# A hybrid encoder step on eight cores: the network's hidden rows packed to 272 columns, and one output-projection tile's products placed between the last head's units

## The chip, the cores and the metric

The kernel runs on 8 cores of one Trainium2 chip, all with the same program on their own share of the data. Four engines of a core matter here: TensorE (PE, products into PSUM), VectorE (DVE), ScalarE (ACT) and GpSimd (POOL); SyncE (SP) issues the transfers. The metric is device microseconds of the slowest core, median of several executions. The profile is one execution; its rows give times from the start of a core's span.

## The reference

One layer for a prompt of 2048 tokens and 8 decoding rows of 16 tokens, in fp32:

```
z = x @ w_in                      -> q latent, kv latent, rotary key, pooling channels
A = chunk-causal attention, 8 heads x 64      B = causal pooling mixer, 4 groups x 128
x1 = LayerNorm(alpha * x + concat(A, B) @ w_o)
up = x1 @ w_up;   c = up[t-2] * w_dw[0] + up[t-1] * w_dw[1] + up[t] * w_dw[2] + b_dw
a, b = split(c)
x2 = LayerNorm(alpha * x1 + (silu(a) * b) @ w_down + sigmoid(x1 @ w_pg) * (p @ w_pe))
```

Model width 1024, hidden width 2816 (22 tiles of 128). The convolution needs the two rows of `up` ahead of each chunk.

## The kernel before

**Columns.** A core owns four chunks of 64 prompt tokens (`GROUPS` x `CHUNK`) and one decoding row of 16 (`NEW`). Features lie on partitions and tokens on columns. Ahead of each chunk stand two halo tokens, so a slot has 66 columns and the whole `NT` = 4 x 66 + 16 = 280. `own` picks the 256 own prompt columns out of the 264, `back` the same shifted by one or two columns. Products run in fp32r with the operands split into a high and a low part: `product` issues three matmuls (lines 89 to 91), high x high, low x high, high x low.

**Three programs follow one another.** `tokens` makes latents, queries and pooling; `attend` makes keys, values and the heads; `network` the rest. `network` writes the instruction streams of all engines by hand; semaphores alone order them.

**Attention** loops over `UNITS`: 8 heads with 8 units (`PER_HEAD`), unit i of a head covering one to five key tiles. At step i TensorE issues `scores(i)` (lines 1221 to 1223) and `values(i - LAG)` with `LAG` = 3 (lines 1237 to 1239). ScalarE takes the exponent and its high half, GpSimd its low half (line 1004). Head 7 has steps 56 to 63; the values of its last unit come at step 66. `spread_inverse` (line 1247) spreads a finished head's inverse sum; head 5's stands at step 56, head 7's at step 72. Then VectorE scales, ScalarE takes the high half of the mix (line 1076) and GpSimd the low half (line 1011, semaphore `mix_lo`).

**w_o.** `network` gives `attend` a function `beside` for each engine, which is called at the end of every step. The eight output tiles of `w_o` are `mixed_tile(n, ks)`: for each k of `ks` one `product` into the tile's bank, the banks of attention being taken over in order (`out_bank`, `wait_free`). The order of the k is `O_ORDER`: pooling (4 to 7) first, then heads 0 to 5 (k = 0, 1, 2), and k = 3, heads 6 and 7, last. At step 67 TensorE's `beside` issues 7 of 8 k of the first `O_EARLY` = 3 tiles; behind the last head's mix the main loop issues their last k, then `first_total(0)` (line 1801), then the other tiles.

**Weights.** `STREAM` lists all weight pieces. SP brings piece n into one of four buffers, ScalarE makes its high half (line 1572), VectorE (pieces in `LOW_BY_DVE`, line 1672) or GpSimd (line 1493) the low half; a buffer is free again when the tile of piece n - 4 is done. The first four pieces are prepared beside the last two heads, tile 0's low half at step 54.

**The residual and LayerNorm.** VectorE adds tile by tile (line 1762), subtracts a pivot that `first_total` provides (`less_pivot`, line 1680) and gathers the sum (line 1685); ScalarE squares, GpSimd gathers the squares; `totals` (lines 1807, 1810) sums over partitions. VectorE's list is in the order n = 0 to 11: low half of piece n if it is VectorE's, residual of tile n - 2, pivot of tile n - 3; so the low half of piece 4 stands behind the first `less_pivot`.

**ConvFFN.** For each of 44 up tiles TensorE issues 8 products, ScalarE evacuates with the third tap (`rows`), VectorE adds the other taps (`convolve`); per pair ScalarE applies Silu, VectorE multiplies (`gates`), ScalarE and GpSimd split the result into `h_hi` and `h_lo`. The down stage runs 8 output tiles of 22 products (528 matmuls); VectorE adds each to `emb` (line 1787). The second LayerNorm and the output end the program.

Of the kernel before, what the change touches and what calls it, by code (L numbers as in the profile page):

```python
# [42 lines left out]
SLOT = HALO + CHUNK  # L43
PQ = GROUPS * SLOT
NT = PQ + NEW
EXT = HIST + SLOT
XT = GROUPS * EXT + NEW
KV = LORA + ROPE
# [1287 lines left out]
EARLY_LOW = (6 * PER_HEAD + 6, 7 * PER_HEAD + 2, len(UNITS) + 2)  # L1336

O_ORDER = (4, 5, 6, 7, 0, 1, 2, 3)
O_EARLY = 3


def network(nc, g, keep, mixh, first, left, base, ctx):
    if True:
# [10 lines left out]
        x_hi, x_lo = sb("x_hi", [P, KD, NT], F32R), sb("x_lo", [P, KD, NT], F32R)  # L1354
        pe_raw = sb("pe_raw", [P, 2, NT])
        pe_hi, pe_lo = sb("pe_hi", [P, 2, NT], F32R), sb("pe_lo", [P, 2, NT], F32R)
        h_hi, h_lo = sb("h_hi", [P, FT, NT], F32R), sb("h_lo", [P, FT, NT], F32R)
        rstd = sb("rstd", [P, NT])
        sig = sb("sig", [P, 2, NT])
        cv, h = sb("cv", [P, 4, NT]), sb("h", [P, NT])  # L1360
        hist, tails = sb("hist", [P, 2 * FT, 2]), sb("tails", [P, 2, 2 * FT, 2])
        seed = sb("seed", [P, 2 * FT, NEW])
        taps, gained = sb("taps", [P, 2 * FT, 4]), sb("gained", [P, 2 * FT, 2])
# [45 lines left out]
        def out_bank(kind, i):  # L1409
            return banks[(FIRST_TILE[kind] + i) % BANKS_F]  # L1410
# [24 lines left out]
        def own(ap):  # L1435

            return ap[:, 0:PQ].rearrange("p (s t) -> p s t", t=SLOT)[:, :, HALO:SLOT]

        def back(ap, by):

# [125 lines left out]
        def _(act):  # L1566
# [38 lines left out]
            def rows(j):  # L1605

                ps = out_bank("up", j)
                act.wait_ge(upped, j + 1)
                if j >= 4:
                    act.wait_ge(gate, j // 2 - 1)  # L1610
                act.activation(cv[:, j % 4, 0:PQ], ps[:, 0:PQ], ACT.Identity, scale=taps[:, j, 2:3], bias=taps[:, j, 3:4])
                ends = ps[:, PQ - 2:PQ - 2 + 2 * NEW].rearrange("p (w t) -> p w t", t=NEW)[:, :, 0:2]
                act.activation(tails[:, :, j, :], ends, ACT.Copy).then_inc(evac, 1)

            def activated(f):
                act.wait_ge(conv, 2 * f + 1)
                act.activation(cv[:, 2 * f % 4, :], cv[:, 2 * f % 4, :], ACT.Silu).then_inc(silu, 1)

            def product_high(f):
                act.wait_ge(gate, f + 1)  # L1620
# [45 lines left out]
        def _(dve):  # L1666
# [41 lines left out]
            def convolve(j):  # L1708

                ps = out_bank("up", j)  # L1710
                c = cv[:, j % 4, :]
                dve.wait_ge(evac, j + 1)
                if j == 0:
                    dve.wait_ge(seed_step, 4)
                dve.scalar_tensor_tensor(c[:, PQ:NT], ps[:, PQ:NT], taps[:, j, 2:3], seed[:, j, :], ALU.mult, ALU.add).then_inc(seeded, 1)
                for i, by in enumerate((1, 2)):
                    tap = taps[:, j, 2 - by:3 - by]
                    if i:
                        dve.wait_ge(tapped, j + 1)
                    dve.scalar_tensor_tensor(own(c), back(ps, by), tap, own(c), ALU.mult, ALU.add)  # L1720
                    if i == 0:
                        dve.wait_ge(seeded, j + 1)
                    op = dve.scalar_tensor_tensor(c[:, PQ + by:NT], ps[:, PQ:NT - by], tap, c[:, PQ + by:NT], ALU.mult, ALU.add)
                    op.then_inc((tapped, conv)[i], 1)

            def gates(f):
                dve.wait_ge(silu, f + 1)
                dve.wait_ge(conv, 2 * f + 2)
                if f:
                    dve.wait_ge(hlo, f)  # L1730
                dve.tensor_tensor(h[:, :], cv[:, 2 * f % 4, :], cv[:, 2 * f % 4 + 1, :], ALU.mult).then_inc(gate, 1)

            def weigh(m):

# [37 lines left out]
            for n in range(12, NW + 3):  # L1772
                weight(n)
                m = n - 3 - FIRST_PIECE["g"]
                if 0 <= m < KD:
                    weigh(m)
                j = n - 3 - FIRST_PIECE["up"]
                if 0 <= j < 2 * FT:
                    convolve(j)
                    if j % 2:  # L1780
                        gates(j // 2)
                i = n - 2 - FIRST_PIECE["down"]
                if 0 <= i < 2 * KD and i % 2:
                    m = i // 2
                    dve.wait_ge(downed, i + 1)
                    dve.wait_ge(summed_y, m + 1)
                    dve.tensor_tensor(r[:, m, :], out_bank("down", m)[:, 0:NT], emb[:, m, :], ALU.add).then_inc(added, 1)
                if n >= 12 and finished(n, 3):
                    less_pivot(*finished(n, 3))
            normalise(1)  # L1790
# [5 lines left out]
        def _(pe):  # L1796
# [23 lines left out]
                    mm.then_inc(mixed, 1)  # L1820

            def beside(pe, i):
                if i == len(UNITS) + LAG:
                    for n in range(O_EARLY):
                        wait_low(pe, n)
                        wait_free(pe, "o", n)
                        mixed_tile(n, O_ORDER[:-1])
# [4 lines left out]
            for n in range(NW):  # L1832
# [21 lines left out]
                elif kind == "down":  # L1854
# [3 lines left out]
                    for k in range(FT // 2):  # L1858
                        f = part * FT // 2 + k
                        if m == 0:  # L1860
                            pe.wait_ge(hlo, f + 1)
                        mm = product(pe, out_bank(kind, m)[:, 0:NT], (hi[:, k, :], lo[:, k, :]), (h_hi[:, f, :], h_lo[:, f, :]),
                                     f == 0, f == FT - 1)
                    mm.then_inc(downed, 1)
                    if i == 2:
# [216 lines left out]
```

## Time and profile before

| | |
|---|---|
| time, median of 3 runs | 605.02 us (604.55 to 607.26) |
| time of the profiled execution | 606.84 us |
| span of its slowest core (core 6) | 605.3 us |
| spans of the other cores | 593.1 to 603.7 us |
| TensorE busy | 547.1 us, 90% |
| VectorE, ScalarE, GpSimd busy | 399.2, 337.0 and 279.0 us |

Rows tell of core 6 unless another core is named. Busy time counts work on the engine, not waiting; "PEclk" is the share of TensorE's full clock that was granted. In a row of the timeline stand the start, the duration, engine, line, operation, tile written and tiles read, shape, count, and in brackets the idle time ahead of it with what ended it. A product's duration holds its latency too: products overlap, so the spacing of their starts is what one costs.

### The profile page before, as it was taken

The numbers are of one execution on the slowest core, as the hardware profiler recorded it, in microseconds if no ns is written. First come the engines' busy times: TensorE is split into PE (matmuls) and PEld (weight loads), VectorE is DVE, ScalarE is ACT, GpSimd is POOL, SyncE is SP. The second block draws the span as 40 slices with busy tenths as digits, with TensorE's granted clock in tenths as the row PEclk, the third lists the DMA queues.
The fourth block names the chain that finished last, engine by engine and source line by source line (L and its number), as shares of the span: only waits on it lengthen the run. The fifth ranks groups of instructions, "written<-read, shape, count | busy, mean of one in ns | idle before, by whom it ended". The sixth has DMA issues, their size and how long they took to land.

```text
span 605.3 us, 12633 instructions; the slowest of 8 cores (593.1 to 605.3 us)
## 1 busy us (share of the span) xinstructions
PE 547.1 (90%) x3877; PEld 514.1 (85%) x3877; DVE 399.2 (66%) x763; ACT 337.0 (56%) x674; POOL 279.0 (46%) x226
## 2 busy tenths in 40 slices
PE   3998869899999999999989779999999999999980
PEld 3997769897778888888979669999999999999970
DVE  3499989767657667475118797878787788532315
ACT  4556666755487676666314683566656666543312
POOL 0220330011044545355337789676666666765713
PEclk9999998999999999897589879999999999999995
DMA  7775626500000000043024324555555546554102
GB/s 204 214 212 162 103 67 193 181 2 0 2 2 1 2 2 2 1 168 134 14 69 141 105 74 146 200 180 165 180 175 173 160 151 232 193 192 144 55 1 76
DMA packets 24052, 67.72 MB, mean 112 GB/s; under 512 B 6706, under 2 KB 9099, under 8 KB 23851
## 3 DMA queue, kind: packets, MB, share of 16 engines
q1 hardware_dynamic: 23668, 66.63, 35.5%
q8 instruction: 33, 0.54, 0.3%
q10 hardware_dynamic: 320, 0.30, 0.2%
q14 instruction: 31, 0.25, 0.1%
HBM read 65.30 MB, written 1.61 MB: 111 GB/s over the span
## 4 chain that ended last, share of the span: by engine, by line
PE 73%; DVE 10%; issue 7%; ACT 5%; DMA 3%; POOL 2%; DVEq 0%; SPq 0%; ACTq 0%; POOLq 0%
PE at_s L89 5%; PE at_m L89 5%; PE at_s L91 5%; PE at_s L90 5%; PE at_m L91 4%; PE at_m L90 4%; PE at_k L89 4%; PE at_k L90 4%; PE at_k L91 4%; PE at_o L89 3%; PE at_o L90 3%; PE at_o L91 3%; PE tk_b L89 3%; PE tk_b L91 3%; PE tk_b L90 2%
## 5 line engine op out<-in xcount | busy, mean ns | idle before, releaser
L1493 POOL TENSOR_TENSOR ff_w_lo<-ff_raw,ff_w_hi 128x1024 fp32r<-128x1024 f32 (+1 forms) x50 | 132.6, 2657 | 37.5 <-ACT ff_w_hi L1572 37.4
L1572 ACT ACTIVATE ff_w_hi<-ff_raw 128x1024 fp32r<-128x1024 f32 (+1 forms) x78 | 87.1, 1118 | 24.0 <-PE at_m L91 9.8
L1004 POOL TENSOR_TENSOR at_p_lo<-at_p,at_p_hi 128x264 fp32r<-128x264 f32 x64 | 58.1, 912 | 83.8 <-ACT at_p_hi L1058 80.5
L89 PE MATMUL tk_b<-keys_keys,tk_ring_hi 128*128 128x288 f32 (+2 forms) x184 | 57.8, 314 | 16.3 <-DVE tk_ring_lo L517 11.0
L91 PE MATMUL tk_b<-keys_keys,tk_ring_hi 128*128 128x288 f32 (+2 forms) x184 | 56.3, 306 | 0.0
L90 PE MATMUL tk_b<-keys_keys,tk_ring_lo 128*128 128x288 f32 (+2 forms) x184 | 56.3, 306 | 0.0
L89 PEld LDWEIGHTS tk_b<-keys_keys,tk_ring_hi 128*128 128x128 f32 x184 | 35.7, 194 | 18.7 <-issue 18.4
L1093 DVE TENSOR_REDUCE at_nm<-at_m 100x1 f32<-100x512 f32 (+1 forms) x64 | 42.5, 687 | 11.2 <-PE at_m L1192 10.2
L89 PE MATMUL at_s<-ff_x_hi,ff_w_hi 128*128 128x280 f32 x136 | 41.2, 303 | 5.8 <-POOL ff_x_lo L1550 5.8
L1672 DVE TENSOR_TENSOR ff_w_lo<-ff_raw,ff_w_hi 128x1024 fp32r<-128x1024 f32 (+1 forms) x28 | 41.8, 1494 | 1.6 <-ACT ff_w_hi L1572 1.6
L517 DVE TENSOR_TENSOR tk_ring_lo<-tk_raw,tk_ring_hi 128x1024 fp32r<-128x1024 f32 (+1 forms) x29 | 34.9, 1213 | 11.1 <-ACT tk_ring_hi L361 11.0
L89 PE MATMUL at_m<-ff_x_hi,ff_w_hi 128*128 128x280 f32 x144 | 42.1, 293 | 0.0
L91 PE MATMUL at_m<-ff_x_lo,ff_w_hi 128*128 128x280 f32 x144 | 42.1, 292 | 0.0
L90 PE MATMUL at_m<-ff_x_hi,ff_w_lo 128*128 128x280 f32 x144 | 42.1, 292 | 0.0
L90 PE MATMUL at_s<-ff_x_hi,ff_w_lo 128*128 128x280 f32 x136 | 40.8, 300 | 0.0
L91 PE MATMUL at_s<-ff_x_lo,ff_w_hi 128*128 128x280 f32 x136 | 40.8, 300 | 0.0
L1054 ACT ACTIVATE at_p<-at_s 128x264 f32<-128x264 f32 x64 | 28.3, 442 | 21.5 <-PE at_s L1223 17.4
L1086 DVE TENSOR_TENSOR keys_keys<-at_k,keys_keys 64x512 fp32r<-64x512 f32 x32 | 22.0, 687 | 27.0 <-ACT keys_keys L1021 26.5
L1221 PE MATMUL at_s<-keys_q_hi,keys_keys 105*128 105x264 f32 (+3 forms) x128 | 38.1, 298 | 0.5 <-ACT at_p L1054 0.3
L1222 PE MATMUL at_s<-keys_q_hi,keys_keys 96*128 96x264 f32 (+3 forms) x128 | 38.0, 297 | 0.0
L1223 PE MATMUL at_s<-keys_q_lo,keys_keys 96*128 96x264 f32 (+3 forms) x128 | 37.8, 296 | 0.0
L361 ACT ACTIVATE tk_ring_hi<-tk_raw 128x1024 fp32r<-128x1024 f32 (+1 forms) x29 | 29.7, 1039 | 14.5 <-DMA tk_raw<-in_w_qu 7.7
(410 smaller groups left out, 1909.1 us busy)
## 6 DMA issues: line engine op xcount, KB each, us to landing
ff_raw<-in_w_up SPq DMA_DIRECT2D x44, 512.0 KB, 3.7
ff_raw<-in_w_down SPq DMA_DIRECT2D x16, 704.0 KB, 5.1
tk_raw<-in_x_all SPq DMA_DIRECT2D x16, 512.0 KB, 4.8
ff_raw<-in_w_o SPq DMA_DIRECT2D x8, 512.0 KB, 5.4
ff_raw<-in_w_pg SPq DMA_DIRECT2D x8, 512.0 KB, 3.5
tk_raw<-in_w_qu SPq DMA_DIRECT2D x6, 512.0 KB, 6.2
ff_res<-in_x_res SPq DMA_DIRECT2D x1, 1120.0 KB, 5.1
out_y<-ff_r SPq DMA_DIRECT2D x8, 140.0 KB, 1.8
```

The source lines that it names most:

```text
L89: pe.matmul(out, lh, rh, start=first, stop=False, skip_group_check=True)
L90: pe.matmul(out, ll, rh, start=False, stop=False, skip_group_check=True)
L91: return pe.matmul(out, lh, rl, start=False, stop=last, skip_group_check=True)
L517: dve.tensor_tensor(lo, staged(n), f32(hi), ALU.subtract).then_inc(low_d, 1)
L1004: pool.tensor_tensor(p_lo[:, i % H_RING, 0:w], p[:, i % P_RING, 0:w], f32(p_hi[:, i % H_RING, 0:w]), ALU.subtract).then_inc(low, 1)
L1093: dve.tensor_reduce(nm[0:width, h % 2, cut, c:c + 1], ps_m[total % M_RING][0:width, :], AX.X, ALU.max, negate=True)\
L1221: pe.matmul(out, k_hi[0:ROWS, cols], keep.q_hi[0:ROWS, h, q0:PQ], start=True, stop=False, skip_group_check=True)
L1222: pe.matmul(out, k_lo[0:QK, cols], keep.q_hi[0:QK, h, q0:PQ], start=False, stop=False, skip_group_check=True)
L1223: mm = pe.matmul(out, k_hi[0:QK, cols], keep.q_lo[0:QK, h, q0:PQ], start=False, stop=True, skip_group_check=True)
L1493: pool.tensor_tensor(w_lo[n % RAWS_F][:, 0:width(n)], raw[n % RAWS_F][:, 0:width(n)], f32(w_hi[n % RAWS_F][:, 0:width(n)]), ALU.subtract). ...
L1572: act.activation(w_hi[n % RAWS_F][:, 0:width(n)], raw[n % RAWS_F][:, 0:width(n)], ACT.Copy).then_inc(whi, 1)
L1672: dve.tensor_tensor(w_lo[n % RAWS_F][:, 0:width(n)], raw[n % RAWS_F][:, 0:width(n)], f32(w_hi[n % RAWS_F][:, 0:width(n)]), ALU.subtract).t ...
```

## The change

The convolution's result, its products and the hidden rows get `NO` = 4 x 64 + 16 = 272 columns without the halo; `joined` addresses the 256 prompt columns of such a tile. The down products read 272 columns, and the addition behind each down tile becomes two instructions, one for the prompt's and one for the new columns, because the residual keeps 280. `O_EARLY` becomes 4. Tile 0's first seven k no longer stand at step 67 but at steps 57, 59, 61 and 63 (`O_BESIDE`), two k at each of the first three and one at the last; step 67 keeps tiles 1, 2 and 3.

```
+OWN = GROUPS * CHUNK
+NO = OWN + NEW
...
-O_EARLY = 3
+O_EARLY = 4
+O_BESIDE = {7 * PER_HEAD + 1: (4, 5), 7 * PER_HEAD + 3: (6, 7), 7 * PER_HEAD + 5: (0, 1), 7 * PER_HEAD + 7: (2,)}
...
-        h_hi, h_lo = sb("h_hi", [P, FT, NT], F32R), sb("h_lo", [P, FT, NT], F32R)
+        h_hi, h_lo = sb("h_hi", [P, FT, NO], F32R), sb("h_lo", [P, FT, NO], F32R)
...
+        def joined(ap):
+            return ap[:, 0:OWN].rearrange("p (s t) -> p s t", t=CHUNK)
...
-                act.activation(cv[:, j % 4, 0:PQ], ps[:, 0:PQ], ACT.Identity, scale=taps[:, j, 2:3], bias=taps[:, j, 3:4])
+                act.activation(joined(cv[:, j % 4, :]), own(ps), ACT.Identity, scale=taps[:, j, 2:3], bias=taps[:, j, 3:4])
...
-                    dve.scalar_tensor_tensor(own(c), back(ps, by), tap, own(c), ALU.mult, ALU.add)
+                    dve.scalar_tensor_tensor(joined(c), back(ps, by), tap, joined(c), ALU.mult, ALU.add)
...
-                dve.tensor_tensor(h[:, :], cv[:, 2 * f % 4, :], cv[:, 2 * f % 4 + 1, :], ALU.mult).then_inc(gate, 1)
+                dve.tensor_tensor(h[:, :], cv[:, 2 * f % 4, 0:NO], cv[:, 2 * f % 4 + 1, 0:NO], ALU.mult).then_inc(gate, 1)
...
-                    dve.tensor_tensor(r[:, m, :], out_bank("down", m)[:, 0:NT], emb[:, m, :], ALU.add).then_inc(added, 1)
+                    ps = out_bank("down", m)
+                    dve.tensor_tensor(own(r[:, m, :]), joined(ps), own(emb[:, m, :]), ALU.add)
+                    dve.tensor_tensor(r[:, m, PQ:NT], ps[:, OWN:NO], emb[:, m, PQ:NT], ALU.add).then_inc(added, 1)
...
             def beside(pe, i):
+                if i in O_BESIDE:
+                    wait_low(pe, 0)
+                    wait_free(pe, "o", 0)
+                    mixed_tile(0, O_BESIDE[i])
                 if i == len(UNITS) + LAG:
-                    for n in range(O_EARLY):
+                    for n in range(1, O_EARLY):
                         wait_low(pe, n)
                         wait_free(pe, "o", n)
                         mixed_tile(n, O_ORDER[:-1])
...
-                        mm = product(pe, out_bank(kind, m)[:, 0:NT], (hi[:, k, :], lo[:, k, :]), (h_hi[:, f, :], h_lo[:, f, :]),
+                        mm = product(pe, out_bank(kind, m)[:, 0:NO], (hi[:, k, :], lo[:, k, :]), (h_hi[:, f, :], h_lo[:, f, :]),
```

## Rows read from the trace of the kernel before

**Rows 1.** All cores: time from first to last instruction, mean granted TensorE clock.

```profile
core 0: 596.7 us, clock 0.962
...
core 5: 597.6 us, clock 0.962
core 6: 605.3 us, clock 0.944
```

**Rows 2.** The page, part 4: the chain that ended last, by engine.

```profile
PE 73%; DVE 10%; issue 7%; ACT 5%; DMA 3%; POOL 2%; DVEq 0%; SPq 0%; ACTq 0%; POOLq 0%
```

**Rows 3.** Stretches of core 6: length, busy us of five engines, PEclk, DMA.

```profile
290.00:295.00 5.00, 5.00 (x27) 5.00 (x26) 0.00 (x0) 1.85 (x4) 2.52 (x3) 0.50 0.00 0
...
305.00:310.00 5.00, 5.00 (x37) 5.00 (x37) 0.00 (x0) 0.00 (x0) 0.29 (x1) 0.92 0.39 126
```

**Rows 4.** Core 6, timeline of TensorE from head 5's spread to the totals.

```profile
278.77 0.67 PE L1247 MATMUL at_k<-at_inverses,at_ones 1*64 1x264 f32 x1 [1.14 <-ACT keys_q_hi L1027]
...
283.53 0.42 PE L1221 MATMUL at_s<-keys_q_hi,keys_keys 105*128 105x264 f32 x1
...
302.02 0.58 PE L89 MATMUL at_m<-keep_mixp_hi,ff_w_hi 128*128 128x280 f32 x1
...
315.54 0.37 PE L89 MATMUL at_m<-keep_mixh,ff_w_hi 128*128 128x280 f32 x1 [2.84 <-POOL keep_mixh L1011]
...
317.32 0.67 PE L1801 MATMUL at_k<-ff_r,ff_ones 128*128 128x280 f32 x1
...
339.56 0.47 PE L1807 MATMUL at_k<-ff_cv,ff_ones 128*128 128x280 f32 x1 [2.03 <-DVE ff_cv L1685]
```

**Rows 5.** Core 0, timeline of TensorE at the same places, to the first total.

```profile
279.37 0.40 PE L1247 MATMUL at_k<-at_inverses,at_ones 1*64 1x264 f32 x1 [1.14 <-ACT keys_q_hi L1027]
...
295.95 0.37 PE L89 MATMUL at_m<-keep_mixp_hi,ff_w_hi 128*128 128x280 f32 x1
...
309.20 0.80 PE L1801 MATMUL at_k<-ff_r,ff_ones 128*128 128x280 f32 x1
```

**Rows 6.** Core 0, TensorE's waits from 279 to 312 us: total, times, longest.

```profile
PE at_o L1237 <- POOL at_p_lo L1004: 0.7, 1, 0.7
```

**Rows 7.** Core 6, two w_o products at half clock, nine apart.

```profile
302.87 0.43 PE L89 MATMUL at_m<-keep_mixp_hi,ff_w_hi 128*128 128x280 f32 x1
...
304.97 0.43 PE L89 MATMUL at_m<-keep_mixh,ff_w_hi 128*128 128x280 f32 x1
```

**Rows 8.** Core 6 at full clock: 288 columns, 36 apart; down tiles, 330 apart.

```profile
40.28 0.29 PE L89 MATMUL tk_b<-keys_keys,tk_ring_hi 128*128 128x288 f32 x1
...
45.07 0.29 PE L89 MATMUL tk_b<-keys_keys,tk_ring_hi 128*128 128x288 f32 x1
...
538.84 0.29 PE L89 MATMUL at_s<-ff_h_hi,ff_w_hi 128*128 128x280 f32 x1
...
581.38 0.29 PE L89 MATMUL at_s<-ff_h_hi,ff_w_hi 128*128 128x280 f32 x1
```

**Rows 9.** Core 6, timeline of VectorE: low halves, gathering, tile 7's residual.

```profile
273.31 2.10 DVE L1672 TENSOR_TENSOR ff_w_lo<-ff_raw,ff_w_hi 128x1024 fp32r<-128x1024 f32 x1
...
319.43 1.22 DVE L1672 TENSOR_TENSOR ff_w_lo<-ff_raw,ff_w_hi 128x1024 fp32r<-128x1024 f32 x1
...
321.47 2.46 DVE L1685 TENSOR_TENSOR ff_cv<-ff_r 128x280 f32<-128x280 f32 x1
...
325.06 0.45 DVE L1685 TENSOR_TENSOR ff_cv<-ff_cv,ff_r 128x280 f32<-128x280 f32 x1 [0.17 <-DVE ff_r L1680]
...
336.34 0.44 DVE L1762 SCALAR_TENSOR_TENSOR ff_r<-ff_res,at_m 128x280 f32<-128x280 f32 x1
```

**Rows 10.** Core 6, timeline of GpSimd: low halves of pieces 3 and 5.

```profile
302.94 2.35 POOL L1493 TENSOR_TENSOR ff_w_lo<-ff_raw,ff_w_hi 128x1024 fp32r<-128x1024 f32 x1
...
321.20 2.42 POOL L1493 TENSOR_TENSOR ff_w_lo<-ff_raw,ff_w_hi 128x1024 fp32r<-128x1024 f32 x1 [4.32 <-ACT ff_w_hi L1572]
```

**Rows 11.** Core 6, groups of VectorE in the up stage: busy us, mean ns.

```profile
L1723 DVE SCALAR_TENSOR_TENSOR ff_cv<-at_m,ff_taps,ff_cv 128x15 f32<-128x15 f32 x16 | 3.6, 222 | 0.1
```

More of the change, by code:

```diff
@@ L1356, in network @@
         pe_hi, pe_lo = sb("pe_hi", [P, 2, NT], F32R), sb("pe_lo", [P, 2, NT], F32R)
-        h_hi, h_lo = sb("h_hi", [P, FT, NT], F32R), sb("h_lo", [P, FT, NT], F32R)
+        h_hi, h_lo = sb("h_hi", [P, FT, NO], F32R), sb("h_lo", [P, FT, NO], F32R)
         rstd = sb("rstd", [P, NT])
         sig = sb("sig", [P, 2, NT])
-        cv, h = sb("cv", [P, 4, NT]), sb("h", [P, NT])
+        cv, h = sb("cv", [P, 4, NT]), sb("h", [P, NO])
         hist, tails = sb("hist", [P, 2 * FT, 2]), sb("tails", [P, 2, 2 * FT, 2])
@@ L1616, in activated @@
                 act.wait_ge(conv, 2 * f + 1)
-                act.activation(cv[:, 2 * f % 4, :], cv[:, 2 * f % 4, :], ACT.Silu).then_inc(silu, 1)
+                act.activation(cv[:, 2 * f % 4, 0:NO], cv[:, 2 * f % 4, 0:NO], ACT.Silu).then_inc(silu, 1)
             def product_high(f):
@@ L1714, in convolve @@
                     dve.wait_ge(seed_step, 4)
-                dve.scalar_tensor_tensor(c[:, PQ:NT], ps[:, PQ:NT], taps[:, j, 2:3], seed[:, j, :], ALU.mult, ALU.add).then_inc(seeded, 1)
+                dve.scalar_tensor_tensor(c[:, OWN:NO], ps[:, PQ:NT], taps[:, j, 2:3], seed[:, j, :], ALU.mult, ALU.add).then_inc(seeded, 1)
                 for i, by in enumerate((1, 2)):
@@ L1719, in convolve @@
                         dve.wait_ge(tapped, j + 1)
-                    dve.scalar_tensor_tensor(own(c), back(ps, by), tap, own(c), ALU.mult, ALU.add)
+                    dve.scalar_tensor_tensor(joined(c), back(ps, by), tap, joined(c), ALU.mult, ALU.add)
                     if i == 0:
                         dve.wait_ge(seeded, j + 1)
-                    op = dve.scalar_tensor_tensor(c[:, PQ + by:NT], ps[:, PQ:NT - by], tap, c[:, PQ + by:NT], ALU.mult, ALU.add)
+                    op = dve.scalar_tensor_tensor(c[:, OWN + by:NO], ps[:, PQ:NT - by], tap, c[:, OWN + by:NO], ALU.mult, ALU.add)
                     op.then_inc((tapped, conv)[i], 1)
```

## The prediction

> **What bounds the kernel now.** I read the cores first, because the time is that of the slowest one. Core 6 ends 8.6 us after core 0 and its mean granted clock is lower [rows 1]. At half clock it spent 2 x (1 - 0.944) x 605.3 = 67.8 us, core 0 2 x (1 - 0.962) x 596.7 = 45.3 us: 22 us more at 1.2 GHz instead of 2.4. Core 1 resembles core 6; the other six resemble cores 0 and 5. The chain that ended last is mostly TensorE [rows 2], so a lower TensorE clock lengthens the time directly.
>
> Where those 22 us lie, the stretches of 5 us tell: core 6 is at 0.50 from 280 to 305 us, the last head's units, with TensorE busy throughout, and returns to full only in the stretch that follows the first w_o products [rows 3]. The clock fell after TensorE had idled 1.14 us at the head's start [rows 4]; core 0 idled as long and fell too [rows 5]. What differs is the return. Core 0 goes from that point to its first w_o product in 295.95 - 279.37 = 16.58 us [rows 5], core 6 in 302.02 - 278.77 = 23.25 us [rows 4]. So core 0 got its clock back among the attention products, and core 6 only when products of the full 128 x 128 with 280 columns ran back to back. That is luck of position: two cores of eight here, and since all shown times lie within 0.5% of each other, I take it that nearly every execution has such a core.
>
> From there to the network's first total (`first_total(0)`) core 6 takes 317.32 - 302.02 = 15.30 us and core 0 309.20 - 295.95 = 13.25 [rows 4, 5]. From the first total to `totals(0)` core 6 needs 339.56 - 317.32 = 22.24 us [rows 4]. That stage is not TensorE's: VectorE runs through it nearly without a gap, and a pass that takes 0.45 us elsewhere takes 2.46 while GpSimd works on a weight's low half [rows 9, 10].
>
> **The change part by part, on core 6's own 605.3 us.**
>
> *Products between the last head's units.* 21 of w_o tile 0's 24 products per output tile (7 of 8 k, three each) move from behind the attention into steps 57, 59, 61 and 63, in groups of 6, 6, 6 and 3. TensorE has no room for them: on core 0 its only wait behind the spread of the inverse is one of 0.7 us for the last unit's low half [rows 6]. A wide product costs 0.129 us at full clock (330 between the first products of two down tiles, 42.54 us) [rows 8] and 0.233 at half (9 in 2.10 us) [rows 7]. In themselves they lengthen the head by 2.7 to 4.9 us. Against that stands the clock. The first group stands where core 6 starts the scores of unit 58, 4.8 us after the spread [rows 4], next to score and value products of 264 columns, and it is the kind of work during which core 6 got its clock back after 302. I take it that the first group runs at half and that the clock is back behind it: 16.58 + 6 x 0.233 + 15 x 0.129 - 0.4 (the last three fill part of that wait) = 19.5 us instead of 23.25, **-3.75**. Bounds while the clock returns: 16.58 + 2.7 - 0.7 = 18.6, and 16.58 + 4.9 = 21.5.
>
> The waits that go with them are long fulfilled. Tile 0's low half is done at 275.4, eight us ahead [rows 9]; the last head's peaks, whose bank the tile takes, are reduced before that pass; of the mixes of heads 0 to 5 that groups three and four read, the last is written at step 57 and read at step 63. Scores and values are queued behind these waits and would wait with them, so I looked; nothing is added.
>
> *Fourth tile begun early.* Step 67 keeps three tiles of 21 products (now 1, 2, 3), so from there to the first total core 6 should take core 0's 13.25 us, as its first products no longer run at half. Behind the last mix there are 12 instead of 9 products; +3 x 0.233 = 0.70, at the half clock that the wait for that mix brings. 13.95 instead of 15.30: **-1.35**. Tile 3's low half on GpSimd ends 3.3 us after step 67 begins [rows 4, 10], and tile 3 needs it 42 products later, 5.4 us; its bank was freed by the last exponent.
>
> *From the first total on.* One tile less is left (24 x 0.129 = 3.1 us), but tile 4 now follows at once and its low half is late: VectorE makes it behind the pass that needs the first total, done at 319.43 + 1.22 = 320.65, 3.3 us after the first total began [rows 9]. TensorE stands still for about 2 us where it used to run tile 3. The tile end comes about 1 us earlier, and that gains nothing: VectorE reaches tile 7's residual at 336.34 [rows 9], 19.0 us after the first total, and TensorE has tile 7 done after about 16. So **0**; the cover is those 3 us. If the standstill brings the half clock back for one tile (24 x 0.104 = 2.5 us) they still hold; for all four tiles (10 us) they don't. Bounds -1 and +2.5 here.
>
> *272 columns in the down stage.* 528 products of 272 instead of 280. TensorE is the bound there: 330 products in a row at even spacing [rows 8]. Spacing in proportion to columns gives 0.129 x 8/280 = 3.7 ns each; between 288 columns (36 in 4.79 us, 0.133) and 280 it is 0.52 ns per column, 4.2 ns [rows 8]. I take 3.7: **-1.95**; bounds 0 and -2.2. The Trainium skill (TensorE: Matmul & The Clock Gate, section Back-to-back issue gap) says that in a stream of loads and products the spacing is set by both operations; if the load were the longer, the eight columns would be free and the sum 1.95 us poorer. The spacings here move with the columns, which speaks against it.
>
> *The rest.* ScalarE's, VectorE's and GpSimd's passes of the up stage shrink by 8 columns or write densely; TensorE's up products keep their 280 columns and cover it: 0. The addition behind each down tile is now two instructions; seven are covered by the next tile, the last one stands on the end's chain and costs a second small pass, 0.22 us by the nearest of 15 columns [rows 11]: **+0.2** (bounds 0.1 and 0.25). No DMA is added; the weight queue waits for the same low halves as before.
>
> **Sum**: -3.75 - 1.35 - 1.95 + 0.2 = -6.85; core 6 would end at 598.45, and with 1.54 us around the span the profiled 606.84 becomes 600.0. The median shown is 1.8 lower, which would give 598.2, but the others then hold the end: core 5 (597.6) loses up to 2.9 + 0.7 us to the added products, if its clock returns no earlier than now, and gains 1.75, 599.4 and 600.9 with what lies around. Between these I forecast **599.7 us**.
>
> **Rivals.**
>
> *The clock stays down all the same* (slower). The groups are too short, or lie badly between narrow products, and on some core the whole last head remains at half, now with 21 more products: 23.25 + 21 x 0.233 = 28.15, +4.9, +0.7 for the three more products, -1.75 behind: +3.85, 609 on the median. For it: core 6 was busy 23 us without return. Against it: six of eight cores returned without any help. Half-clock time costs (23.25 - 16.58)/22 = 0.3 us per us, so it decides from some 13 us at half in place of the present 25. The Trainium skill (same page, Part 1, The HAM clock gate) has the throttled state as the default that activity releases; core 6's trace shows that being busy was not enough by itself, only the wide products were followed by the return.
>
> *TensorE too late behind the first total*: the standstill before tile 4 leaves it at half for the rest of the w_o tiles, and VectorE waits: about +2.5 to +3, 602.5.
>
> *The early tile shortens the stage*: the 3.1 us of one tile come through because VectorE was waiting for TensorE after all: 596.6. VectorE's closed row of passes speaks against it.
>
> *The weight load binds in the down stage*: 601.6.
>
> *The half-clock stretch isn't what sets a usual execution*, or it moves to another head: then what is left is 2.7 - 0.4 + 0.7 - 1.75, about +1.2 us, 606.
>
> **How the numbers follow.** Forecast 0.60 (597.5 to 601.5), clock stays down 0.12, TensorE late 0.10, early tile counts 0.08, weight load binds 0.04, no stuck core before or a new one 0.06. 0.5% of 605.02 is 3 us, about what a measurement tells from nothing: faster is below 602.0, slower above 608.0. Faster: 0.58 + 0.08 + 0.04 + 0.03 = 0.73; within: half of TensorE late, the last rival and scraps, 0.15; slower: 0.12. The range from 597.0 to 604.0 takes in the forecast's bounds, the late tile and the binding load, and leaves out the stuck clock and most of the last rival.
>
> **What would show it.** Right: no core with half clock through the last head, all between 18 and 21.5 us from the spread to step 67; some 14 us on to the first total; 22.2 us more to `totals(0)` with a TensorE gap of about 2 us ahead of tile 4; down products 0.125 apart, the stage 66.5 instead of 68.4 us. Wrong: a core still at 0.50 to 305 us, totals earlier or later than 22 us behind the first total, or a down spacing of 0.129.

## The result: 600.15 us, 0.87% faster

The changed kernel takes 600.15 us (median of 6 executions, 599.0 to 603.05) beside 606.15 us for the kernel before (604.55 to 620.05); without the one execution of 620.05 us the ratio is 0.9913, with a 95% interval from 0.9889 to 0.9937. The forecast was 599.7 us, range 597 to 604.

The profiled execution of the changed kernel took 603.05 us, the longest of its six. Its core spans, with the mean granted clock (the counterpart of [rows 1]):

```profile
core 0: 594.0 us, clock 0.959
...
core 6: 599.6 us, clock 0.958
core 7: 601.5 us, clock 0.948
```

No core is at 0.944 any more, which was the mark of the cores that stayed at half clock through the last head. The slowest core is now core 7. Its stretches of 5 us in the last head (length, busy us and count of TensorE, weight loads, VectorE, ScalarE, GpSimd, then PEclk, DMA share, GB/s; the counterpart of [rows 3]):

```profile
280.00:285.00 5.00, 3.86 (x26) 2.90 (x26) 1.71 (x1) 3.11 (x6) 2.78 (x3) 0.78 0.34 109
285.00:290.00 5.00, 5.00 (x32) 5.00 (x30) 1.65 (x2) 3.76 (x8) 1.65 (x2) 0.54 0.66 237
290.00:295.00 5.00, 5.00 (x49) 5.00 (x48) 1.80 (x1) 2.78 (x7) 3.42 (x5) 1.00 0.28 96
```

The clock is back by 290 us; core 6 of before is at 0.50 in all five stretches from 280 to 305 us. From 290 to 295 us TensorE starts 49 matmuls here and 27 on core 6 of before. TensorE's timeline on core 7 (the counterpart of [rows 4]; the line numbers are a few higher in the new file):

```profile
282.61 0.94 PE L1249 MATMUL at_k<-at_inverses,at_ones 1*64 1x264 f32 x2 [1.14 <-ACT keys_q_hi L1029]
...
287.20 0.43 PE L91 MATMUL at_m<-keep_mixp_hi,ff_w_hi 128*128 128x280 f32 x1
287.90 0.43 PE L91 MATMUL at_m<-keep_mixp_hi,ff_w_hi 128*128 128x280 f32 x1
...
291.38 0.29 PE L91 MATMUL at_m<-keep_mixp_hi,ff_w_hi 128*128 128x280 f32 x1
291.76 0.29 PE L91 MATMUL at_m<-keep_mixp_hi,ff_w_hi 128*128 128x280 f32 x1
...
301.48 0.37 PE L91 MATMUL at_m<-keep_mixp_hi,ff_w_hi 128*128 128x280 f32 x1
...
313.28 0.38 PE L91 MATMUL at_m<-keep_mixh,ff_w_hi 128*128 128x280 f32 x1 [2.84 <-POOL keep_mixh L1013]
...
316.02 0.67 PE L1810 MATMUL at_k<-ff_r,ff_ones 128*128 128x280 f32 x1
...
319.70 0.37 PE L91 MATMUL at_s<-keep_mixp_hi,ff_w_hi 128*128 128x280 f32 x1 [2.59 <-DVE ff_w_lo L1679]
...
338.18 0.71 PE L1816 MATMUL at_k<-ff_cv,ff_ones 128*128 128x280 f32 x2 [1.27 <-DVE ff_cv L1692]
```

The first group at step 57 runs at half (three products in 0.70 us), the second at step 59 at full clock (0.38). From the spread to step 67 it is 18.87 us, on to the first total 14.54, on to the totals 22.16. Ahead of tile 4 TensorE waits 2.59 us for VectorE's low half.

The down stage on the same core, first products of two tiles 264 products apart (the counterpart of [rows 8]):

```profile
540.99 0.29 PE L91 MATMUL at_o<-ff_h_hi,ff_w_hi 128*128 128x272 f32 x1
...
574.27 0.29 PE L91 MATMUL at_s<-ff_h_hi,ff_w_hi 128*128 128x272 f32 x1
```

33.28 us for 264 products are 126.1 ns each, where the kernel before had 128.9 [rows 8]. From the first to the last down product it is 66.91 us on every core, 68.39 before.

**Where the time came from.** Core 7 of after against core 6 of before, from the two timelines, [rows 4, 8] and the stages between:

| stretch | before, core 6 | after, core 7 | difference |
|---|---|---|---|
| start to the spread of head 5 | 278.77 | 282.61 | +3.84 |
| to step 67 | 23.25 | 18.87 | -4.38 |
| to the first total | 15.30 | 14.54 | -0.76 |
| to the totals | 22.24 | 22.16 | -0.08 |
| to the first down product | 177.92 | 177.38 | -0.54 |
| down stage | 68.39 | 66.91 | -1.48 |
| last down product to the end | 19.43 | 18.99 | -0.44 |
| span | 605.30 | 601.46 | -3.84 |

The first line lies ahead of everything that the change touches. It is a difference between executions: the spread comes at 274.8 to 279.4 us on the eight cores of before, at 274.6 to 282.6 us on those of after. Core 7 of after comes last for two reasons. At 170 us it is already 4.1 us behind core 0 of its execution, and then it spends 10.2 us at half clock from 173.6 us on, where core 0 spends 3.4: the same 80 matmuls take 15.9 us on core 7 and 12.8 on core 0. The other five executions of the changed kernel took 599.0 to 600.4 us.

In two of the three groups of experiments whole dies were granted less clock through long stretches in most executions, of the kernel before too (the up products then take 179 us instead of 166); from those groups stages at an undisturbed clock are compared, and whole times only of executions without it.

### The profile page after: what moved, and what is told of

It is laid out like the page before. It is cut to its first block, busy times and chain, and to the rows that moved or that the text cites. A ratio compares the mean times of both kernels' runs of the same rounds, so it can differ in the third digit from the quotient of the medians.

```text
span 601.5 us, 12647 instructions; the slowest of 8 cores (594.0 to 601.5 us)
## 1 busy us (share of the span) xinstructions
PE 541.3 (90%) x3877; PEld 510.2 (85%) x3877; DVE 399.7 (66%) x771; ACT 336.6 (56%) x674; POOL 279.9 (47%) x226
## 4 chain that ended last, share of the span: by engine, by line
PE 74%; DVE 11%; issue 6%; ACT 4%; DMA 2%; POOL 2%; DVEq 0%; ACTq 0%; POOLq 0%; SPq 0%
PE at_m L91 5%; PE at_m L93 5%; PE at_m L92 5%; PE at_s L91 5%; PE at_s L93 5%; PE at_s L92 5%; PE at_k L91 4%; PE at_k L93 4%; PE at_k L92 4%; PE at_o L91 3%; PE at_o L93 3%; PE at_o L92 3%; PE tk_b L91 3%; PE tk_b L93 3%; PE tk_b L92 3%
## 5 line engine op out<-in xcount | busy, mean ns | idle before, releaser
L91 PE MATMUL tk_b<-keys_keys,tk_ring_hi 128*128 128x288 f32 (+2 forms) x184 | 59.8, 325 | 16.2 <-DVE tk_ring_lo L519 11.3
L92 PE MATMUL tk_b<-keys_keys,tk_ring_lo 128*128 128x288 f32 (+2 forms) x184 | 58.2, 316 | 0.0
L93 PE MATMUL tk_b<-keys_keys,tk_ring_hi 128*128 128x288 f32 (+2 forms) x184 | 58.1, 316 | 0.0
L91 PEld LDWEIGHTS tk_b<-keys_keys,tk_ring_hi 128*128 128x128 f32 x184 | 37.6, 204 | 18.4 <-issue 18.1
L92 PEld LDWEIGHTS tk_b<-keys_keys,tk_ring_lo 128*128 128x128 f32 x184 | 37.7, 205 | 0.1
L93 PEld LDWEIGHTS tk_b<-keys_keys,tk_ring_hi 128*128 128x128 f32 x184 | 37.5, 204 | 0.0
```

What stands on the lines that cost most here:

```text
L91: pe.matmul(out, lh, rh, start=first, stop=False, skip_group_check=True)
L92: pe.matmul(out, ll, rh, start=False, stop=False, skip_group_check=True)
L93: return pe.matmul(out, lh, rl, start=False, stop=last, skip_group_check=True)
```

## Experiments

The diffs are against the changed kernel unless it says otherwise. "Step 67" is the first w_o product behind the attention's last value product. The half-clock lengths are read from the trace's record of the granted clock, for the stretch between the spread of head 5 and step 67.

**Columns alone.**

```
-O_EARLY = 4
-O_BESIDE = {7 * PER_HEAD + 1: (4, 5), ...}
+O_EARLY = 3
+O_BESIDE = {}
...
-                    for n in range(1, O_EARLY):
+                    for n in range(O_EARLY):
```

> The change's first half alone: 272 columns, three tiles at step 67 and none between the units. Theory (the gain is the clock of the last head): one or two cores again stay at half clock through the whole last head, 23 us and more from the spread to step 67 and about 15.3 us on to the first total; only the down stage is shorter, 66.9 instead of 68.4 us. About 1.4 us faster than before, 604.7 us. Rival (the columns are the gain): some 600 us.

The down stage took 66.91 us on all eight cores, so the 1.48 us belong to the columns by themselves. The last head was as irregular as before: five cores spent 10.2 us at half clock, and core 7 spent 27.3 us, with 314.94 - 291.69 = 23.25 us from the spread to step 67. Core 7, timeline and one stretch of 5 us, to compare with [rows 3, 4]:

```profile
291.69 0.67 PE L1249 MATMUL at_k<-at_inverses,at_ones 1*64 1x264 f32 x1 [1.15 <-ACT keys_q_hi L1029]
...
314.94 0.58 PE L91 MATMUL at_m<-keep_mixp_hi,ff_w_hi 128*128 128x280 f32 x1
```

```profile
305.00:310.00 5.00, 5.00 (x27) 5.00 (x27) 0.00 (x0) 1.48 (x4) 1.77 (x2) 0.50 0.00 0
```

**Placement alone**: the kernel before with the four groups and the fourth tile.

```
-O_EARLY = 3
+O_EARLY = 4
+O_BESIDE = {7 * PER_HEAD + 1: (4, 5), ...}
...  (beside as in the change; all columns stay 280)
```

> The change's second half alone: tile 0 between the units and four tiles early, 280 columns everywhere. Theory: no core stays at half clock, 17 to 19 us from the spread to step 67, 14.3 to 14.6 on to the first total, 22.2 to the totals, down stage 68.4: 4.5 us faster than before, 601.6 us. Rival (the placement gives nothing by itself): 606 us.

Core 4, timeline of TensorE:

```profile
275.63 0.40 PE L1247 MATMUL at_k<-at_inverses,at_ones 1*64 1x264 f32 x1 [1.15 <-ACT keys_q_hi L1027]
...
294.52 0.38 PE L89 MATMUL at_m<-keep_mixp_hi,ff_w_hi 128*128 128x280 f32 x1
```

All eight cores came from the spread to step 67 in 17.3 to 18.9 us, with 3.4 or 6.8 us at half; the down stage stayed at 68.39 us. The undisturbed execution took 602.42 us. The two parts are independent: one gives the last head, the other the down stage.

**All four early tiles at step 67, none between the units.**

```
-O_BESIDE = {7 * PER_HEAD + 1: (4, 5), ...}
+O_BESIDE = {}
...
-                    for n in range(1, O_EARLY):
+                    for n in range(O_EARLY):
```

> 272 columns and four tiles early, but all four at step 67, nothing between the units. Theory: cores stay at half clock in the last head as before, and the 21 + 3 products ahead of the first total cost 2.7 to 3.5 us that the stage behind it does not give back (22.2 us to the totals): 3 us slower than the columns alone, 608 us. Rival (the tile begun early shortens the stage behind the first total): the same as the columns alone or up to 3 us faster, 602 to 605 us.

Core 3, timeline of TensorE:

```profile
278.13 0.67 PE L1249 MATMUL at_k<-at_inverses,at_ones 1*64 1x264 f32 x1 [1.14 <-ACT keys_q_hi L1029]
...
301.38 0.58 PE L91 MATMUL at_m<-keep_mixp_hi,ff_w_hi 128*128 128x280 f32 x1
...
319.54 0.67 PE L1810 MATMUL at_k<-ff_r,ff_ones 128*128 128x280 f32 x1
```

Core 3 was at half for 27.3 us and needed 23.25 us to step 67; its first total came 18.16 us later. The other cores reached the first total 16.1 to 19.8 us behind step 67 (14.25 to 14.64 in the change), and the totals were still 21.7 to 23.2 us away. The two undisturbed executions took 608.5 and 610.7 us. The fourth tile alone gives nothing; it is the place between the units that does.

**Three early tiles instead of four** (tile 0 between the units, 1 and 2 at step 67), run in two groups.

```
-O_EARLY = 4
+O_EARLY = 3
```

> The change with three tiles early instead of four: tile 0 between the units as in the change, step 67 with tiles 1 and 2 only. Theory (the stage behind the first total is bound by VectorE, GpSimd and ScalarE, so each product ahead of it costs its time): 17 to 19 us from the spread to step 67, then 11 us instead of 14.4 to the first total, still 22.2 us to the totals: 3.4 us faster than the change, 596.7 us. Rival (TensorE binds behind the first total; a tile not begun early comes back there): 25 us to the totals, 600 us as the change.

> The changed kernel with three tiles begun early instead of four: tile 0 between the last head's units as in the change, tiles 1 and 2 at step 67. Theory (the stage from the first total to the totals belongs to VectorE and GpSimd, so each tile ahead of the first total costs its 24 products): step 67 to the first total 11.3 us instead of 14.3, the totals 22.2 us behind the first total all the same, no core at half clock through the last head; some 3 us less than the changed kernel, 597 us, ratio 0.985. Rival (the fourth tile is needed to have TensorE ready in time): the totals 24 to 25 us behind the first total and the time that of the changed kernel, 600 us.

Timeline of TensorE on core 2 of the first run, which was undisturbed:

```profile
296.00 0.38 PE L91 MATMUL at_m<-keep_mixp_hi,ff_w_hi 128*128 128x280 f32 x1
...
305.07 0.57 PE L91 MATMUL at_m<-keep_mixh,ff_w_hi 128*128 128x280 f32 x1 [2.84 <-POOL keep_mixh L1013]
...
307.31 0.67 PE L1810 MATMUL at_k<-ff_r,ff_ones 128*128 128x280 f32 x1
...
329.50 0.47 PE L1816 MATMUL at_k<-ff_cv,ff_ones 128*128 128x280 f32 x1 [2.45 <-DVE ff_cv L1692]
```

It is 11.31 to 11.34 us from step 67 to the first total on all 16 cores, and 22.0 to 22.4 from there to the totals. The fourth tile of the change costs 3 us and gives nothing back: the totals stand some 22.2 us behind the first total with four early tiles, with three, and [rows 4] in the kernel before. The whole time does not show it. The only one of ten executions that can be compared took 601.7 us: its core 3 took 600.0 us, the others 590.9 to 595.0. The finding rests on the stages alone.

**Two early tiles** (`O_EARLY = 2`).

> The changed kernel with two tiles begun early: tile 0 between the last head's units, tile 1 alone at step 67. Theory: step 67 to the first total falls by another 24 products, to about 8.3 us; six tiles are left behind it, 6 x 3.1 = 18.6 us, and TensorE finishes tile 7 some 19.7 us after the first total where VectorE wants it at 19.0, so the totals come at 22.5 to 23.5 us: 595 to 596 us. Rival (the low halves or the clock bind first, TensorE then waits or runs at half in the long stretch without wide products ahead of the first total): totals at 25 us or later, no gain over three tiles, 597 us or more.

Core 4, timeline of TensorE:

```profile
299.64 0.57 PE L91 MATMUL at_m<-keep_mixh,ff_w_hi 128*128 128x280 f32 x1 [2.84 <-POOL keep_mixh L1013]
...
301.49 0.81 PE L1810 MATMUL at_k<-ff_r,ff_ones 128*128 128x280 f32 x1
...
326.60 0.47 PE L1816 MATMUL at_k<-ff_cv,ff_ones 128*128 128x280 f32 x1 [1.10 <-DVE ff_cv L1692]
```

The first total comes 8.2 to 8.6 us behind step 67 as forecast, but the totals 24.6 to 25.2 us behind it, later than forecast: with six tiles left TensorE issues the last w_o product only 20.1 to 20.7 us after the first total (17.3 to 17.5 in the change), partly at half clock, and VectorE now waits for it. So with two early tiles TensorE sets the stage. Step 67 to the totals is 32.8 to 33.8 us, no better than the 33.5 of three tiles. The undisturbed execution took 599.11 us.

**256 columns in the down products.** The down products of the 16 new columns are left out.

```
-  product(pe, out_bank(kind, m)[:, 0:NO], ..., (h_hi[:, f, :], h_lo[:, f, :]), ...)
+  product(pe, out_bank(kind, m)[:, 0:OWN], ..., (h_hi[:, f, 0:OWN], h_lo[:, f, 0:OWN]), ...)
...
-  dve.tensor_tensor(r[:, m, PQ:NT], ps[:, OWN:NO], emb[:, m, PQ:NT], ALU.add)
+  dve.tensor_tensor(r[:, m, PQ:NT], r[:, m, PQ:NT], emb[:, m, PQ:NT], ALU.add)
```

> The down stage with products of 256 columns instead of 272: the down products of the 16 new columns are left out. Theory (the spacing follows the columns with a fixed part, as between 280 and 272: 0.35 ns per column): spacing 0.121 us, the down stage from first to last product 63.9 us instead of 66.9. Rival (a floor set by the weight load, which 272 columns have nearly reached and which explains why the eight columns gave less than their share): spacing 0.125 to 0.127, the stage 66 us or more. In proportion to the columns alone it would be 63.0.

Core 6, first products of two tiles 198 apart:

```profile
547.64 0.28 PE L91 MATMUL at_m<-ff_h_hi,ff_w_hi 128*128 128x256 f32 x1
...
571.06 0.28 PE L91 MATMUL at_s<-ff_h_hi,ff_w_hi 128*128 128x256 f32 x1
```

23.42 / 198 = 118.3 ns, the stage 63.2 us: 256/272 of 66.91 would be 63.0. The floor is refuted, and so is the fixed part with which I expected 63.9. The steps are uneven, though: 280 to 272 columns gave 2.8 ns, 272 to 256 gave 7.8, which is 0.35 and 0.49 ns per column. On the line between 280 and 256 a product of 272 columns would take 125.4 ns; it takes 0.7 more, 0.4 us over 528 products. What makes 272 a little dear stays open.

**The groups later**: twelve products at step 61, nine at step 63.

```
+O_BESIDE = {7 * PER_HEAD + 5: (4, 5, 6, 7), 7 * PER_HEAD + 7: (0, 1, 2)}
```

> The changed kernel with tile 0's 21 products put later between the last head's units: twelve of them at step 61 and nine at step 63, none at steps 57 and 59. Theory (the clock returns with the first full-width products, so a core that does not return by itself now stays at half until step 61): on such a core the half clock lasts 13.65 us and the way from the spread of head 5 to step 67 is about 22 us; the others 6.83 or 10.24 us at half and 19 to 20.5 us; no core stays for 27 us. Rival (any products between the units do, wherever they stand, since they only keep TensorE busier): 3.41 or 6.83 us at half and 17.3 or 18.9 us on all cores, as in the change.

Core 5, two stretches of 5 us:

```profile
285.00:290.00 5.00, 5.00 (x30) 5.00 (x30) 1.80 (x1) 3.18 (x8) 3.65 (x5) 0.52 0.36 109
290.00:295.00 5.00, 5.00 (x46) 5.00 (x46) 0.00 (x0) 1.85 (x4) 2.36 (x3) 1.00 0.00 0
```

Five cores spent 6.8 us at half and three 10.2, with 18.5 and 20.0 us to step 67. This is half a result. The rival that any place serves is out, since 10.2 us does not occur on any core with the groups at steps 57 and 59. But all eight cores came back before the first w_o product, as core 5 here (its first group starts at 290.94, the clock was back at 289.8), so none showed whether a core that doesn't would have waited for step 61.

**Only the first group.** Six products at step 57; the other fifteen of tile 0 go to step 67.

```
+O_BESIDE = {7 * PER_HEAD + 1: (4, 5), len(UNITS) + LAG: (6, 7, 0, 1, 2)}
```

> The changed kernel with only the first group of six products between the last head's units (step 57); the other fifteen products of tile 0 stand at step 67 with tiles 1 to 3. Theory (six full-width products amid the narrow ones bring the clock back): half clock 3.41 or 6.83 us on all cores, the way from the spread of head 5 to step 67 15.4 or 17.0 us, then 16.3 us to the first total instead of 14.4. Rival (the clock needs the later groups too): 10.24 us or more at half on several cores, one with 27 us and 23 us or more to step 67 among them.

Seven cores had 3.4 or 6.8 us at half, 15.8 to 17.4 us to step 67 and 15.4 to 16.7 on to the first total. On six of them the clock returned 2.7 to 3.1 us behind the group's first product; the seventh came back by itself just as the group began. That one group is enough for the return is likely and not shown: without any group ahead of the return 15 of 32 cores (the kernel before, the columns alone, all four tiles at step 67, the groups later) came back after no more than 6.8 us as well. Core 0 came back 0.15 us ahead of the group, and it fell once more in the last units, where nothing wide stood any more. Core 0's stretches:

```profile
281.00:286.00 5.00, 5.00 (x51) 4.78 (x50) 2.68 (x2) 3.64 (x9) 3.36 (x4) 1.00 0.33 105
290.00:295.00 5.00, 4.59 (x28) 4.02 (x27) 3.09 (x3) 0.88 (x3) 3.56 (x3) 0.53 0.15 48
```

It took 18.49 us from step 67 to the first total, at half again in part. The same second fall is on core 1 of the columns alone. It is on no core that has all four groups and a tile at step 67.

**The third tile into the wait for the last mix.** Tile 1 stays at step 67; tile 2's 21 products stand behind the spread of head 7, where TensorE waits 2.84 us.

```
-O_EARLY = 4
+O_EARLY = 3
+O_AT = {len(UNITS) + LAG: (1,), 9 * PER_HEAD: (2,)}
...
-                if i == len(UNITS) + LAG:
-                    for n in range(1, O_EARLY):
+                if i in O_AT:
+                    for n in O_AT[i]:
```

> Three tiles begun early, the third moved: tile 0 between the last head's units, tile 1 at step 67, tile 2 only behind the spread of the inverse of head 7, in the stretch in which TensorE otherwise waits about 2.8 us for the last mix. Theory: tile 2's 21 products (2.7 us) fill that wait and cost nothing, the last products run at full clock because TensorE did not idle: step 67 to the first total about 8.5 us, the totals 22.2 us behind it, 594 us, ratio about 0.98. Rival (the wait for the last mix is not idle time that can be filled; the tile's products delay the mix's own products or come late): 11 us from step 67 to the first total, 597 us.

> The version with three tiles begun early, the third behind the spread of the inverse of head 7, timed again beside the one with two. Theory: step 67 to the first total 8.2 us and 21.8 us to the totals as in its first profile, 594 us where no core is disturbed, ratio 0.98 to the kernel before. Rival (the 6.4 us that the stages gained come back later): a ratio above 0.985.

Core 4 of the second run, timeline of TensorE:

```profile
293.35 0.38 PE L91 MATMUL at_m<-keep_mixp_hi,ff_w_hi 128*128 128x280 f32 x1
296.62 0.62 PE L1249 MATMUL at_k<-at_inverses,at_ones 1*64 1x264 f32 x2 [0.34 <-issue]
301.55 0.71 PE L1811 MATMUL at_k<-ff_r,ff_ones 128*128 128x280 f32 x2
...
323.37 0.71 PE L1817 MATMUL at_k<-ff_cv,ff_ones 128*128 128x280 f32 x2 [2.48 <-DVE ff_cv L1693]
```

The wait is gone, the last nine products run at full clock, and all 16 cores have 8.2 us from step 67 to the first total and 21.8 to the totals: 30.0 us where the change has 36.6. Beside the kernel before, the ratio is 0.9859 in the second run, interval 0.9810 to 0.9908, with 592.55 to 598.07 us in undisturbed executions; the one undisturbed execution of the first run took 594.17 us. So it beats the kernel before, and between step 67 and the totals also the change. Of these 6.6 us the whole time shows some 3: 0.9859 against 0.9913, timed in different groups and with intervals that overlap, so that the gain over the change is shown by the stages alone. The ratio lies on the rival's side of 0.985, but the rival's reason is not seen: in the second run's trace the totals to the first down product take 177.3 to 177.9 us, the down stage 66.91 and the rest 19.0 to 19.6, as in the change. In the profiled execution one core (core 2) holds the end; it reached the spread of head 5 at 284.15 us, the other cores at 274.5 to 281.7, and it is the one that had 10.2 us at half from 175 us on.

**Nothing at step 67 at all**: two early tiles, tile 1 in that wait. The diff is against the experiment just above.

```
-O_EARLY = 3
-O_AT = {len(UNITS) + LAG: (1,), 9 * PER_HEAD: (2,)}
+O_EARLY = 2
+O_AT = {9 * PER_HEAD: (1,)}
```

> Two tiles begun early: tile 0 between the last head's units, tile 1 behind the spread of the inverse of head 7, in TensorE's wait for the last mix; nothing of w_o at step 67. Theory: step 67 to the first total 5.5 us; six tiles are left behind it, and at full clock TensorE reaches the last product 19.5 us after the first total, so the totals come at 23.5 to 24 us, 29.2 us from step 67 where the version with three tiles has 30.0: 593.5 us, some 0.6 us less. Rival (without tile 1 at step 67 the clock falls at the last head's end, or a low half is late): totals 25 us or more behind the first total, 594 us or more, no better than three tiles.

The ratio to before is 0.9925 (0.9888 to 0.9962), median 600.33 us: no gain over the change, and worse than with three tiles. Core 4, timeline of TensorE:

```profile
303.04 0.67 PE L1249 MATMUL at_k<-at_inverses,at_ones 1*64 1x264 f32 x1 [3.19 <-DVE at_inverses L1138]
303.51 0.64 PE L1249 MATMUL at_k<-at_inverses,at_ones 1*64 1x264 f32 x1
...
333.83 0.47 PE L1817 MATMUL at_k<-ff_cv,ff_ones 128*128 128x280 f32 x1 [1.22 <-DVE ff_cv L1693]
```

Tile 1 at step 67 had been covering a wait. Without it TensorE stands 3.19 us for the inverse of head 7, the clock falls, and most of tile 1's products then run at half. That I had priced tile 1 at its 2.7 us was the mistake. Its price at step 67 was 0: head 7's spread comes 22.1 us behind head 5's with tile 1 at step 67 and 22.1 to 22.2 without it, and 20.6 to 20.7 in both on the cores with the shorter half clock.

## Why the prediction was right, and where its terms were off

**The last head, -3.75: right in cause, measured -4.38.** The half clock is what set the time, and the groups between the units end it. Three things show it. First, the cores: without groups (the kernel before, the columns alone, all four tiles at step 67) 4 of 24 cores spent 27.3 us at half and 10 more 10.2 us; with the four groups (the change and seven profiles of experiments that keep them and a tile at step 67) 64 of 64 spent 3.4 or 6.8, and on 63 of these the clock came back 1.4 to 3.1 us behind the first group's first product. Second, the executions: of 15 undisturbed ones of the kernel before, timed beside the last experiments, 11 had a core with a mean clock of 0.945 or less and took 604.7 to 608.1 us; the 4 without took 599.4 to 603.3. None of the 48 core records of the change is below 0.948. These executions have no trace, so the mean clock stands in for the last head here. By it "nearly every execution" was somewhat too much, it is three of four, and the rival that this stretch does not set a usual execution does not hold. Third, the stages: a core of before that got its clock back by itself needs 52.2 to 53.8 us from the spread to the totals (core 0 the former), one that did not 60.8 (core 6), the change 54.0 to 55.6. The change does not make a good execution better, it pays about 2 us per core to rule out the bad one.

What was mis-sized is the first group's term, 6 x 0.233. Core 0's 16.58 us already hold 6.8 us at half by the granted clock, and the forecast set 1.4 us more at half on top of them. On core 7 the six products did run at half, but within a half-clock time that stayed at 6.8 us, so that narrow products ran at full clock in their stead. With 6 x 0.129 the same sum gives 18.9, and 18.87 was measured. That lies within the bounds of 18.6 and 21.5; the two cores with 3.4 us at half came in 17.3, below them and outside the 18 to 21.5 us that the prediction named as a sign of being right.

Which property of the groups brings the clock back is not shown: no run put narrow products at the same steps, so the width and the mere addition of products were not told apart there.

TensorE of core 6 of before had been busy throughout the 5-us stretches at 0.50 [rows 3], and so had the three other cores that stayed there for 27.3 us; with wide products among the narrow ones 0.54 is followed by 1.00 on core 7. The Trainium skill (TensorE: Matmul & The Clock Gate, Part 1, The HAM clock gate) has the throttled state as the default, which activity releases. Core 7's trace agrees; on those 4 of 24 cores TensorE was busy by the profile for 23 us and more, and the release did not come before the first w_o products.

**Step 67 to the first total, 13.95 us forecast, 14.25 to 14.64 measured.** The step that failed is the price of the fourth tile's last products, +3 x 0.233. On core 0 of before the nine last products run almost all at full clock; the clock falls only at the eighth. Its timeline, which gives the 13.25 us on which the step rested [rows 5]:

```profile
307.76 0.37 PE L89 MATMUL at_m<-keep_mixh,ff_w_hi 128*128 128x280 f32 x1 [2.84 <-POOL keep_mixh L1011]
...
308.61 0.33 PE L89 MATMUL at_k<-keep_mixh,ff_w_hi 128*128 128x280 f32 x1
308.73 0.43 PE L90 MATMUL at_k<-keep_mixh,ff_w_lo 128*128 128x280 f32 x1
...
309.20 0.80 PE L1801 MATMUL at_k<-ff_r,ff_ones 128*128 128x280 f32 x1
```

Nine took 1.44 us there; the twelve of the change take 316.02 - 313.28 = 2.74, nearly all at half. The difference is 1.3 us and not 0.7. The two terms of the head miss in opposite directions; that their sum, -5.10 forecast and -5.14 measured on core 7, comes out so close is luck.

**From the first total to the totals, 0: right.** 22.06 to 22.38 us on the cores of the change, with a standstill of 2.59 us ahead of tile 4 (forecast about 2). VectorE's order there is the same as in [rows 9] and the pass beside GpSimd's low half takes as long:

```profile
318.07 1.22 DVE L1679 TENSOR_TENSOR ff_w_lo<-ff_raw,ff_w_hi 128x1024 fp32r<-128x1024 f32 x1
...
320.11 2.44 DVE L1692 TENSOR_TENSOR ff_cv<-ff_r 128x280 f32<-128x280 f32 x1
...
334.96 0.44 DVE L1769 SCALAR_TENSOR_TENSOR ff_r<-ff_res,at_m 128x280 f32<-128x280 f32 x1
```

Tile 7's residual stands 18.94 us behind the first total, 19.02 before. The rivals "TensorE too late" and "the early tile shortens the stage" are refuted by it. The cover was real, but smaller than the 3 us of the prediction. On core 7 the clock was at half from 320.3 to 323.7 us, behind the standstill, and the last w_o product starts 17.5 us behind the first total and not at about 16: some 1.4 us ahead of tile 7's residual. With two early tiles TensorE ran past it and the totals came at 25 us. What the prediction did not draw from its own finding is that a tile ahead of the first total then costs its whole 24 products: three early tiles save 3 us of the 14.4, and three with one in the wait 6.2.

**272 columns, -1.95 forecast, -1.48 measured.** This term came out a quarter too large: 3.7 ns per product by proportion, 2.8 measured. The rival that the weight load binds gave 0; at 256 columns products are 118.3 ns apart, so 126 ns is no floor. The Trainium skill (same page, section Back-to-back issue gap) has load and product together set the spacing; in these traces it moves with the product's columns from 280 down to 256, and no bound by the load shows.

**The tail, +0.2 forecast.** From the last down product to the second totals' first matmul it is 2.40 us instead of 2.35. The two additions cost 0.05 more than the one, below the bound of 0.1.

**The clock stays down (slower).** No core of 64 did it. The sum over core 7's stages behind the spread is -5.22 - 0.54 - 1.48 - 0.44 = -7.68, of which -6.65 stand in the terms forecast as -6.85. Of the rest, the tail's -0.49 is a difference between cores: from the last down product to the end the cores of before take 18.9 to 19.6 us, those of the change 19.0 to 19.4. The -0.54 ahead of the first down product is not. It lies between the totals and the first product that reads x1: 11.4 to 11.9 us on the cores of before, 11.1 to 11.3 in the change. With the placement alone, at 280 columns, this takes 11.3 us, so the gain comes with the placement. The forecast had nothing for it, and its cause stays open.

**From core 6 to the median.** The forecast put the median above core 6's own 598.2 us because other cores would then hold the end, with a span of 599.4 us. They do, a little earlier: in the five executions other than the profiled one the slowest core is core 2, 3, 4 or 6, with a span of 597.2 to 598.7 us. The profiled one took 603.05 us instead of the 600.0 of the sum, mostly because its core 7 came late into the last head. That the median, 600.15, comes so close to 599.7 is in part luck, as the terms missed by up to 0.6 us in both directions.

## What to carry to other kernels

Where the slowest core sets the time, look for stages that some cores run at half clock and others don't: removing that chance can be worth more than the products it costs, and a handful of full-width products among narrow ones did it here. Before putting work ahead of a point, see which engine sets the stage behind it; if it isn't the one relieved, the work costs its full price, and the place to put it is an existing wait of its engine. A piece of work that fills a wait has the price 0, and taking it out saves nothing.

## What was not expected of the hardware

The clock fell again, among narrow products, 10.2 us after its return (core 0 with one group), though TensorE had had no gap since the return. So a return does not hold by itself.

The last head was not the only such place. In six of the fourteen profiles one core spent 10.2 us at half from 171 to 175 us on. In four of them (the change, all four tiles at step 67, the filled wait in the second run, the 256 columns) it came to head 5's spread 2 to 4 us behind the next core and was the last to end. The change, core 7, and below it core 0 of the same execution, in the same 5 us:

```profile
175.00:180.00 5.00, 5.00 (x25) 4.60 (x24) 2.77 (x8) 3.72 (x8) 2.74 (x4) 0.50 0.00 0
...
175.00:180.00 5.00, 5.00 (x49) 4.87 (x48) 0.73 (x2) 3.71 (x9) 3.25 (x4) 1.00 0.01 3
```

25 matmuls against 49, TensorE busy throughout in both. No experiment put wide products there; whether it would give back that time is open.
